# Where turned outputs, mixing pieces and row sums stand among an attention stage's matmuls

### What is the reference?

```python
def spatial_gating_unit(z, ln_g, ln_b, w_s, b_s):
    u, v = jnp.split(z, 2, axis=-1)
    v = layer_norm(v, ln_g, ln_b).reshape(bsz, seq // 128, 128, 8, 256)
    w = jnp.where(chunk_causal(pos, pos)[None], w_s, 0)
    sv = jnp.einsum("gpq,bnqgc->bnpgc", w, v) + b_s.T[None, None, :, :, None]
    return u * sv.reshape(bsz, seq, 2048)

# attention of 128 queries t; the top 256 admissible keys by an indexer's score
q_lat = jnp.einsum("bthd,chd->bthc", qb, w_uk)
att = jnp.einsum("bthc,btkc->bthk", q_lat, c_sel) * 128 ** -0.5
p = jax.nn.softmax(jnp.where(valid[:, :, None, :], att, -jnp.inf), axis=-1)
o_lat = jnp.einsum("bthk,btkc->bthc", p, c_sel)
y_b = jnp.einsum("bthc,chd->bthd", o_lat, w_uv)

# the rest of the layer
mixed = g_a * (y_a @ w_oa) + g_b * (y_b @ w_ob)
h = x + mixed @ w_out
hn = rms_norm(h, norm2_g)
h = h + (silu(hn @ w_ff_gate) * (hn @ w_ff_up)) @ w_ff_down
out = rms_norm(h, final_g)
```

### What was edited?

Turns become one per head, eight transposes at slot 7 of the next head with twelve output buffers instead of four. Half chunks pause at slots 8, 17, 26 and 35; pieces run in the last three. The row sums are written to score banks 0 and 1 ahead of head 0's half chunks, and the Bs arithmetic is spread between the evictions of those chunks. The mixing of branches waits for the last turn only behind its first sixteen matmuls.

```diff
-    Ons = [V(181 * KB + s * 256, [128], BF16) for s in range(4)]
+    Ons = [V(181 * KB + s * 256, [128], BF16) for s in range(12)]
-    PAUSES = (4, 9, 14, 25)
+    PAUSES = (8, 17, 26, 35)
-    def pair_at(G):
+    def turn_at(G):
         h, n = divmod(G, NH)
-        if G < 0 or n + 1 not in PAUSES:
-            return None
-        p = 4 * h + PAUSES.index(n + 1) - 1
-        return p if 0 <= p < 64 else None
-    PIECES = (4, 14, 25)
+        return h - 1 if 1 <= h <= 16 and n == 7 else None
+    PIECES = (17, 26, 35)
...
-            pe.matmul(ps[bank()][:, :], lhsT=ones, rhs=wsT[:, r * 512:(r + 1) * 512], start=True, stop=True).then_inc(p_rw, 1)
+            pe.matmul(ps[r][:, :], lhsT=ones, rhs=wsT[:, r * 512:(r + 1) * 512], start=True, stop=True).then_inc(p_rw, 1)
...
-        def turn_out(p):
+        def turn_out(h):
             b = bank()
-            pe.wait_ge(v_On, 2 * p + 2)
-            for B in (2 * p, 2 * p + 1):
-                last = pe.transpose(out=psb[b][:, B % 2 * 128:(B % 2 + 1) * 128], in_=Ons[B % 4], identity=identb[:])
+            pe.wait_ge(v_On, 8 * h + 8)
+            for i in range(8):
+                last = pe.transpose(out=psb[b][:, i * 128:(i + 1) * 128], in_=Ons[(8 * h + i) % 12], identity=identb[:])
             last.then_inc(p_To, 1)
+        row_sums(0)
+        row_sums(1)
         for f in range(32):
             half_chunk(f)
-        row_sums(0)
-        row_sums(1)
+        pe.wait_ge(v_B, 2)
...
         pe.wait_ge(a_E, NG)
-        pe.wait_ge(v_On, 128)
-        pe.wait_ge(a_yb, 64)
-        pe.wait_ge(v_sv, 32)
         pe.wait_ge(d_ya, 16)
...
             mm_k(ps[b0][:, :], lambda kc: WM[0][pn % 3][:, kc, cs], lambda kc: yaT[:, kc, tsl], 16).then_inc(p_mx, 1)
+            if u == 0:
+                pe.wait_ge(v_On, 128)
+                pe.wait_ge(a_yb, 16)
+                pe.wait_ge(v_sv, 32)
             mm_k(ps[b0 + 1][:, :], lambda kc: WM[1][pn % 3][:, kc, cs], lambda kc: ybT[:, kc, tsl], 16).then_inc(p_mx, 1)
...
+        def take_turned(h):
+            act.wait_ge(p_To, h + 1)
+            act.copy(out=ybT[:, h, :], in_=psb[turn_bank[h]][:, 0:1024]).then_inc(a_yb, 1)
...
+        dve.wait_ge(d_bsb, 16)
+        dve.wait_ge(d_c, 80)
         for c in range(16):
+            if c == 0 or c == 8:
+                dve.wait_ge(p_rw, c // 8 + 1)
+            last = dve.scalar_tensor_tensor(out=Bs[:, c, :], in0=ps[c // 8][:, c // 2 % 4 * 128:(c // 2 % 4 + 1) * 128], scalar=bT[:, c:c + 1],
+                                            in1=Bs[:, c, :], op0=ALU.mult, op1=ALU.add)
+            if c % 8 == 7:
+                last.then_inc(v_B, 1)
             if c % 2:
                 take_chunk(c)
```

More of the change, by code:

```diff
@@ L314, in tile_done_in @@
         return {(4 * T + 3) // 3: T for T in range(8)}.get(h)
-    pj_free = [(a_pj if e % 2 == 0 else v_pj, e // 2 + 1) for e in range(16)] + [(v_B, 1), (v_B, 2)]
+    pj_free = [(a_pj if e % 2 == 0 else v_pj, e // 2 + 1) for e in range(16)]
     chunk_bank = {c: 6 + c % 2 for c in range(16)}
@@ L319, in build_program @@
     for G in range(NG + 8):
-        f, p, k = half_at(G), pair_at(G), piece_at(G)
+        f, p, k = half_at(G), turn_at(G), piece_at(G)
         if f is not None and f % 2 == 0:
@@ L486, in pool_program @@
                 pool.wait_ge(p_PV, NG)
-                pool.wait_ge(p_To, 64)
+                pool.wait_ge(p_To, 16)
                 pool.wait_ge(d_ys, 128)
@@ L757, in pe_program @@
                 half_chunk(half_at(G))
-            if pair_at(G) is not None:
-                turn_out(pair_at(G))
+            if turn_at(G) is not None:
+                turn_out(turn_at(G))
             if piece_at(G) is not None:
@@ L969, in take_chunk @@
                 act.copy(out=Vaug[h % 2][:, 4 * (e - 8):4 * (e - 8) + 4, 0:128], in_=b[:, :].rearrange("p (a b) -> p a b", a=4)).then_inc(a_pj, 1)
-        def take_turned(p):
-            act.wait_ge(p_To, p + 1)
-            act.copy(out=ybT[:, p // 4, p % 4 * 256:(p % 4 + 1) * 256], in_=psb[turn_bank[p]][:, 0:256]).then_inc(a_yb, 1)
+        def take_turned(h):
+            act.wait_ge(p_To, h + 1)
+            act.copy(out=ybT[:, h, :], in_=psb[turn_bank[h]][:, 0:1024]).then_inc(a_yb, 1)
         for c in range(16):
@@ L983, in act_program @@
                 act.activation(out=Es[G % 4], in_=ps[G % 4][:, :], func=AF.Exp, scale=SCALE).then_inc(a_E, 1)
-            p, c = pair_at(G - 3), chunk_at(G - 3)
+            p, c = turn_at(G - 3), chunk_at(G - 3)
             if c is not None and c % 2 == 0:
@@ L1173, in normalise @@
             dve.wait_ge(v_ch, ch.up())
-            if B >= 4:
-                dve.wait_ge(p_To, B // 2 - 1)
-            dve.tensor_scalar(out=Ons[B % 4], in0=ps[4 + B % 2][:, 0:128], scalar1=rcp[:, 0:1], scalar2=None, op0=ALU.mult).then_inc(v_On, 1)
-        for c in range(16):
+            if B >= 12:
+                dve.wait_ge(p_To, (B - 12) // 8 + 1)
+            dve.tensor_scalar(out=Ons[B % 12], in0=ps[4 + B % 2][:, 0:128], scalar1=rcp[:, 0:1], scalar2=None, op0=ALU.mult).then_inc(v_On, 1)
+        dve.wait_ge(d_bsb, 16)
+        dve.wait_ge(d_c, 80)
+        for c in range(16):
+            if c == 0 or c == 8:
[4 more added lines that the diff above has]
+                last.then_inc(v_B, 1)
             if c % 2:
@@ L1183, in dve_program @@
         dve.wait_ge(v_ch, ch.up())
[L1184 to L1192, removed]
         dve.wait_ge(v_B, 2)
```

### Where does the old version spend its time?

The page is one execution under the profiler, slowest core; times in us unless marked ns, Lnnn a source line. Parts: engine busy times, 40 slices in busy tenths (PEclk is TensorE's granted clock), DMA queues, the critical chain, the costliest instruction groups (busy, mean ns, idle before and its releaser), DMA issues.

```text
span 2902.7 us, 54383 instructions; the slowest of 8 cores (2876.0 to 2902.7 us)
## 1 busy us (share of the span) xinstructions
PE 2764.1 (95%) x18770; PEld 1436.3 (49%) x18770; DVE 1400.1 (48%) x2566; ACT 1162.5 (40%) x2081; POOL 167.3 (6%) x141
## 2 busy tenths in 40 slices
PE   4999999999999899999999999979999999999998
PEld 2554333333334348888888444434444444444443
DVE  3771587769595938888877332232012112101115
ACT  4771577778875137777788100022000000000002
POOL 1110000000000000000000000000000000000000
PEclk9999999999999999999999999989999999999999
DMA  8668244457656952323121999936747666473792
GB/s 210 186 156 143 50 71 77 80 96 110 97 99 123 194 145 46 75 46 75 31 75 13 175 151 172 174 59 73 86 67 80 79 81 84 59 87 54 84 113 116
DMA packets 297094, 289.91 MB, mean 100 GB/s; under 512 B 44800, under 2 KB 261888, under 8 KB 289920
## 3 DMA queue, kind: packets, MB, share of 16 engines
q0 software_dynamic: 215264, 147.43, 42.2%
q1 hardware_dynamic: 81568, 139.00, 16.6%
HBM read 383.49 MB, written 50.33 MB: 149 GB/s over the span
## 4 chain that ended last, share of the span: by engine, by line
PE 89%; DMA 3%; DVE 3%; ACT 2%; issue 2%; another core or an unknown queue 1%; DVEq 0%; POOL 0%; ACTq 0%; POOLq 0%; SPq 0%
PE ps L106 50%; PE ps L605 14%; PE ps L734 4%; PE ps L602 4%; PE ps L556 4%; PE ps L704 4%; PE ps L722 4%; PE ps L619 3%; DMA arena<-w_in 2%; PE ps L639 2%; PE ps L533 1%; DMA arena<-w_ob 1%; ACT arena L983 1%; DVE arena L1122 1%
## 5 line engine op out<-in xcount | busy, mean ns | idle before, releaser
L106 PE MATMUL ps<-arena 128*128 128x512 bf16 (+1 forms) x8256 | 1503.4, 340 | 23.8 <-DMA arena<-w_out 15.0
L106 PEld LDWEIGHTS ps<-arena 128*128 128x128 bf16 x8256 | 732.9, 98 | 760.5 <-issue 35.1
L605 PE MATMUL ps<-arena 128*128 128x512 bf16 x2048 | 473.8, 385 | 11.4 <-ACT arena L918 5.1
L1122 DVE TENSOR_SCALAR_CACHE_REDUCE arena<-arena 128x512 bf16<-128x512 f32 (+7 forms) x160 | 418.0, 2613 | 19.8 <-DVE arena L1116 1.3
L936 ACT ACTIVATE arena<-ps,arena 128x512 bf16<-128x512 f32 x576 | 360.6, 693 | 147.9 <-PE ps L619 126.5
L983 ACT ACTIVATE arena<-ps 128x512 bf16<-128x512 f32 x576 | 339.1, 599 | 105.2 <-PE ps L722 80.8
L1013 ACT ACTIVATE arena<-ps 128x512 f32<-128x512 f32 x88 | 52.5, 597 | 795.9 <-PE ps L106 795.9
L1304 DVE TENSOR_TENSOR arena<-ps,arena 128x512 bf16<-128x512 f32 x88 | 60.9, 692 | 542.7 <-PE ps L106 542.7
L605 PEld LDWEIGHTS ps<-arena 128*128 128x128 bf16 x2048 | 192.3, 99 | 261.9 <-issue 58.2
L1229 DVE TENSOR_TENSOR arena<-arena 128x512 bf16<-128x512 bf16 x576 | 234.5, 420 | 63.5 <-ACT arena L983 45.5
L734 PE MATMUL ps<-arena 128*128 128x129 bf16 x2304 | 230.2, 222 | 11.1 <-DVE arena L1229 9.7
(11 more groups left out here) (138 smaller groups left out, 1640.0 us busy)
## 6 DMA issues: line engine op xcount, KB each, us to landing
arena<-w_in POOLq DMA_DIRECT2D x22, 2048.0 KB, 22.7
arena<-x_all SPq DMA_DIRECT2D x38, 1024.0 KB, 6.7
arena<-w_ff_gate POOLq DMA_DIRECT2D x22, 1024.0 KB, 17.0
arena<-w_ff_up POOLq DMA_DIRECT2D x22, 1024.0 KB, 21.5
arena<-w_ff_down POOLq DMA_DIRECT2D x12, 1536.0 KB, 21.9
g_s<-arena SPq DMA_DIRECT2D x64, 256.0 KB, 5.1
arena<-g_s SPq DMA_DIRECT2D x64, 256.0 KB, 9.6
v_s<-arena SPq DMA_DIRECT2D x32, 256.0 KB, 3.8
```

The lines of the kernel that those rows point to most:

```text
L106: last = pe.matmul(out, lhsT=lhsT(kc), rhs=rhs(kc), start=kc == 0, stop=kc == n - 1)
L605: mm = pe.matmul(ps[6 + u % 2][:, :], lhsT=WF[u // 8 % 2][:, kc, c * 128:(c + 1) * 128], rhs=xnT[:, kc, th * 512:(th + 1) * 512], start=kc ...
L1122: dve.tensor_scalar(out=Mtm[:, 0:nk], in0=sc[:, 0:nk], scalar1=mid[:, c], scalar2=0.0, op0=ALU.is_gt, op1=ALU.add, accum_out=cnt[:, cc]).t ...
```

### What were the times without the change?

| what | before |
| --- | --- |
| measured time, median of 3 (range) | 2896.47 us (2893.66 to 2896.97) |
| profiled execution, its own time / span | 2903.78 / 2902.7 us |
| TensorE busy in the span | 2764.1 us (95%) |
| VectorE / ScalarE busy | 1400.1 us (48%) / 1162.5 us (40%) |
| granted TensorE clock, mean of the slowest core | 0.989 |
| exponential on ScalarE (L983), 576 of them | 339.1 us, mean 599 ns |
| mask multiply on VectorE (L1229), 576 of them | 234.5 us, mean 420 ns |
| Bs arithmetic on VectorE (L1190), 16 instructions | 4.24 us, from 1077.69 us |
| first value matmul of attention | 1082.66 us |
| load of the biases into Bs, 1,024 KB, issue to landing | 6.9 us |

### What happened to the run time?

Run time went down by 0.71%.

The changed kernel took 2874.98 us, median of four runs (2872.42 to 2882.39), against 2896.72 us for four runs of the kernel before. The ratio is 0.9929 with a 95% interval of 0.9908 to 0.995, so 14.5 to 26.7 us were gained. The forecast was 2880 us. Nine of the later executions, in which the cores of one or both dies were granted a lower clock, took 2,949 to 3,392 us and are left out of every comparison.

The account below looks back on a forecast made before the run. TensorE, running almost without a gap in attention, was taken as the bound. Gains in the heads, 1 us net loss at the start and 0.5 us at the end summed to 17 us: 2896.5 to about 2880 us, 8 in 10 between 2870 and 2890.

Parts of the forecast that it names:

- The gain in the heads: Attention heads with pieces: waits at pieces go, 1.3 to 2.2 us per head over 10.7 heads, 14 to 23 us gained.
- some restart of the stream: At the pieces in attention: restarting TensorE's stream should go along with the 14.0 us of waits; no separate size given.
- pieces that stand alone in new slots: Pieces in slots 17, 26 and 35 take a bank finished two slots earlier, so their eviction wait should go.
- ScalarE's copies: Only in the strongest slower case: 1,024-wide copy in one lump, ScalarE and VectorE limit the pauses; 2902 us, slower 0.04.
- The start: Start of attention: 5 us lost waiting for the bias load, about 4 gained from moved VectorE operations, 1 us net loss.
- run out of banks: Start of attention: TensorE runs out of banks at about 1066.5, bias load lands at 1070, resumes near 1071.6.
- the whole 4.24 us of that arithmetic: Start of attention: sixteen VectorE operations of 4.24 us no longer hold up the first products; about 4 us gained.
- The end: End of attention: half a microsecond gained from head 14's last half chunk being one slot earlier.
- the mixing begins when the w_ob weights land: End: w_ob lands 25 us after head 14's last half chunk; beginning with the gMLP's half therefore gains little.

Follow-up runs that it names:

- a run with the same attention stage: Kernel before with only the waits for the last turn and its copy moved behind the mixing's first sixteen matmuls; profiled run 2903.18 us.

### Why was the prediction right, and which of its terms were not?

**The cause.** Turning a head's eight outputs in one place, away from the pieces, is what made the kernel faster. Three users share two PSUM banks: chunks of the next head's keys and values, turns of finished outputs, and mixing pieces. While a turn stood between a finished chunk and a piece, the piece got the bank that the chunk had just filled, and TensorE waited 14.0 us in 31 places for its eviction. After the change these waits are zero, and attention from its first value matmul to its last turn takes 512.6 us for 529.4. With the turns put back in pairs ahead of the pieces, with copies to match and nothing else, 14.3 us of waits came back and the stretch took 522.3 us. With the turns by head but all pauses and pieces in their old slots, the waits stayed away and it took 512.2 us. No run had turns in pairs away from the pieces, so what the batch of eight gives of itself is not shown.

**The gain in the heads, put at 14 to 23 us: right (15.3 us, by the kernel with the old start and end).** The step was to count the waits at the pieces and some restart of the stream, 1.3 to 2.2 us in each head with pieces; it measured 34.38 - 32.87 = 1.5 us.

**Its reason was half right.** The prediction gave the gain to pieces that stand alone in new slots. The slots gave nothing of their own, as the old ones show (512.2 us against 512.6): a piece needs no better slot, only no turn just ahead of it. In a head without pieces the new slots even cost 0.6 us (31.66 for 31.03 us), 0.4 us of it in one wait, for which the pause at slot 35 is the likely reason, not tested alone. There it leaves one short group (scores and values alone, 0.45 us) between the end of a head's last block and the first use of a bank which that block's normalising must release, two groups on. The trace of the changed kernel shows that wait for VectorE, at the head's second group, on core 1:

```profile
1445.52 0.40 PE L731 MATMUL ps<-arena 128*128 128x129 bf16 x4
1445.76 0.39 PE L719 MATMUL ps<-arena 128*128 128x128 bf16 x4
1445.98 0.40 PE L731 MATMUL ps<-arena 128*128 128x129 bf16 x4
1446.21 0.59 PE L701 MATMUL ps<-arena 128*128 128x512 bf16 x2
1446.64 0.39 PE L719 MATMUL ps<-arena 128*128 128x128 bf16 x4
1447.44 0.40 PE L731 MATMUL ps<-arena 128*128 128x129 bf16 x4 [0.41 <-DVE arena L1175]
```

**A term that the prediction left out of its sum: ScalarE's copies.** One copy of 1,024 columns took 1.012 us, and four of 256 took 4 x 0.373 us in the kernel before. With the one copy split into four in the same place, every head was 0.2 us longer, some 3 us in all. That is no share of the gain over the kernel before, which spread its four copies over the head: with turns in pairs and copies spread again, a head without pieces took 31.69 us, 0.03 more than with one copy. From the two sizes a copy costs about 0.16 us before its first column. The Trainium skill, page "Perfetto Trace Analysis", section "Optimizing Scalar/DVE Operations", puts ScalarE's overhead on PSUM at about 51 ns, says that latency in a profile is about twice such a figure, and says that grouping helps if the engine is saturated. Here the overhead measured three times 51 ns, and grouping helped an engine that was busy for 26.0 of a head's 32.86 us, or 79%.

**The start, put at 1 us lost: right in kind, wrong in size (4.7 us lost up to the first value matmul, some 3.2 us in all).** The prediction saw that the row-sum arithmetic now waits for the biases and holds up the first eviction. Two sizes failed, and the clock was left out. First, it had TensorE run out of banks 5.8 us into the stage, which is about 2 us for each of three chunks; key chunks take about 0.9 us (four matmuls of 512 columns), three of them were done 3.3 us into the stage, and the stall was 6.9 us on core 1 (5.5 to 6.9 over the cores) and not 5. TensorE's timeline after, core 1:

```profile
1054.95 0.59 PE L678 MATMUL ps<-arena 128*128 128x512 bf16 x2 [1.21 <-ACT arena L917]
1055.38 2.87 PE L701 MATMUL ps<-arena 128*128 128x512 bf16 x12
1065.13 7.25 PE L701 MATMUL ps<-arena 128*128 128x512 bf16 x20 [6.88 <-DVE arena L1162]
1072.21 8.16 PE L106 MATMUL ps<-arena 128*128 128x128 bf16 x128
1080.21 1.06 PE L719 MATMUL ps<-arena 128*128 128x128 bf16 x16
1083.24 0.40 PE L731 MATMUL ps<-arena 128*128 128x129 bf16 x4 [1.98 <-DVE arena L1227]
```

Second, it booked the whole 4.24 us of that arithmetic as saved; the wait ahead of the first value matmul fell from 3.9 to 2.0 us only, since the first exponential and mask multiply still come before it. Before, core 7:

```profile
1082.66 0.59 PE L734 MATMUL ps<-arena 128*128 128x129 bf16 x4 [3.89 <-DVE arena L1229]
```

Third, behind the new stall TensorE went on at its lower level, 1.2 GHz: its granted clock was 0.50 (the number ahead of the DMA share) in core 1's window from 1,064 to 1,070 us.

```profile
1064.00:1070.00 6.00, 4.87 (x12) 1.81 (x13) 2.71 (x8) 0.59 (x1) 0.00 (x0) 0.50 0.90 246
```

The 20 key matmuls behind the stall took 7.25 us where all 32 took 7.79 us before; over the cores the lower clock cost 1.3 to 2.3 us. With the start put back, the first value matmul came 22.0 us into the stage on every core, against 26.1 to 28.3 us. Some 1.5 us came back behind it, where the shorter wait left five of eight cores at full clock and the longer one had left none: about 3.2 us lost net.

**The end, put at 0.5 us: too small (about 2.8 us), and by a step that failed.** The prediction held that the mixing begins when the w_ob weights land. On the profiled core TensorE's wait of 1.1 us behind the last turn did end with that landing; on the other seven a wait of 1.1 to 1.3 us ended with the copy of the last turn. The new order took 0.8 us of that. It also spared the clock: before, TensorE stood idle for 1.0 us ahead of the last turn and for about a microsecond behind it, and the first 22.5 us of mixing got a mean granted clock of 0.87 to 0.93, some of it at the lower level of 1.2 GHz and then all at 2.4 GHz. After, it goes from the last turn straight into the mixing, the clock stays at 1.00 on seven of eight cores, and the 1,024 matmuls take 221.0 us on most of these where they took 222.7 to 224.0. The first 22.5 us of the mixing on core 7, before and after:

```profile
1613.06:1635.56 22.50, 22.50 (x98) 9.97 (x99) 4.87 (x8) 0.00 (x0) 1.76 (x2) 0.93 1.08 197
```

```profile
1597.97:1620.47 22.50, 22.50 (x108) 10.24 (x106) 6.14 (x9) 1.01 (x1) 2.28 (x2) 1.00 1.11 204
```

The Trainium skill, page "TensorE: Matmul & The Clock Gate", section "What's actually happening", lists these two levels; the changed kernel's trace agrees, where the granted clock is 0.50 or 1.00 and nothing between, but with the end part alone two cores stood at 0.81 for 160 us of an earlier stage. But the gap alone doesn't settle it: with this part alone on the old kernel the gap was gone on all cores, and four of eight still fell to 0.92 or 0.93. Over the five kernels with the new order the full clock was kept on 25 of 40 cores, and on none of 16 without it, so seven of eight was luck in part.

**The total.** Heads 15.3, start -3.2 and end 2.8 us make about 15 us, near the forecast 17 (2880 us); 21.7 us were measured on the slowest core, and the median core gained about 11 us. With the start and end put back, the median core gained 12.7 us: these two parts gave nothing together. The other 7 us are not the change's, as far as the traces tell: two cores of the profile before waited 12.8 and 15.0 us for w_out, a wait that a run with the same attention stage did not have, and attention began on average 3.4 us earlier in the one trace than in the other, after the same instructions. So the predicted time came true by luck in part: the loss at the start was put too low, the gain at the end was put too low, and the slowest core had help from outside.

### What carries over to other kernels?

Where several users rotate through two banks, count for each use whose eviction it waits for, and how many instructions stand between: a user that comes seldom does harm when it stands right behind the one that fills. Put it where no third user follows (here a batch of eight per head; pairs in such places were not run). Before moving work ahead of a stage's evictions, find out when its operands land, how many banks TensorE fills until then at the pace of the matmuls that are really there, and what the lower clock behind the stall costs. Where the slowest core is noisy, compare the median core too.

### What did the runs show that was not expected?

A wait that goes is not all gained: with 14.3 us of waits at the pieces back, the stretch grew by 9.7 us only, as TensorE's waits for VectorE at the value matmuls fell from 8.9 to 5.1 us. The granted clock fell on four of eight cores that ran one program through the same pause, and not on the other four. And a kernel timed by its slowest core carries waits and clocks that come and go: the stage that both kernels share up to attention ended anywhere from 1,048 to 1,079 us on the cores of one execution, the last two on cores that had run at a granted clock of 0.81 for 160 us (core 0's was 1.00).
